# Giving the shared rotary key its own projection tile, a duplicated one, instead of a place in the gate tile

## What was changed

The rotary key leaves the gate tile, which becomes 36 columns wide (`GATES` is 32 + 4), in its weights, in its transfer and in its splitting. A third tile `mkv 2` is added in each layer behind `mkv 1`; its 128 columns are `mkr` twice, so that its bank holds the rotary key on both halves of the partitions. The two copies of ScalarE go away; the turning reads this bank, and so does VectorE's product with the cosines, which releases it.

```diff
-        jobs += [("gB", l, h, 0) for h in range(H)] + [("mkv", l, j) for j in range(2)]
+        jobs += [("gB", l, h, 0) for h in range(H)] + [("mkv", l, j) for j in range(3)]
...
         def width(job):
-            return P
+            return GATES if job[0] == "gba" else P
...
-                for j in range(2):
+                for j in range(3):
                     tile("mkv", j)
...
-                def swap_halves(src, dst, *names):
+                def swap_halves(job, dst, *names):
+                    ps = bank(*job)
                     for n in range(4):
                         m = n ^ 1
-                        ins = a(dst[32 * n:32 * n + 32, :], src[32 * m:32 * m + 32, 0:S], ACT.Copy)
+                        ins = a(dst[32 * n:32 * n + 32, :], ps[32 * m:32 * m + 32, 0:S], ACT.Copy)
...
                 await_split("gba", l)
-                for half in range(2):
-                    a(kr[ROPE * half:ROPE * half + ROPE, :], bank("gba", l)[ROPE:P, 0:S], ACT.Copy)
                 a(graw, bank("gba", l)[0:GATES, 0:S], ACT.Copy).then_inc(release("gba", l), 1)
...
-                swap_halves(kr, tmp[:, 0, :], "kr_rot", l)
+                await_split("mkv", l, 2)
+                swap_halves(("mkv", l, 2), tmp[:, 0, :], "kr_rot", l)
...
                 dve.wait_ge(*after("kr_rot", l))
-                link(v.tensor_tensor(kr[:, :], kr[:, :], cosT, ALU.mult))
+                v.tensor_tensor(kr[:, :], bank("mkv", l, 2)[:, 0:S], cosT, ALU.mult).then_inc(release("mkv", l, 2), 1)
+                dve.wait_ge(*read("mkv", l, 2))
...
-    cut["gba"] = np.concatenate([cut["gb"], cut["pad"], cut["ga"], cut["pad"], cut["mkr"]], -1)
+    cut["gba"] = np.concatenate([cut["gb"], cut["pad"], cut["ga"]], -1)
+    cut["mkv"] = np.concatenate([cut["mkv"], cut["mkr"], cut["mkr"]], -1)
```

More of the change, by code:

```diff
@@ L1572, in turn_queries @@
                     act.wait_ge(*((after("kr", l), after("ckv_norm", l, 1))[h] if h < 2 else after("qr_sb", l, h - 2)))
-                    swap_halves(bank("qr", l, h), tmp[:, h % 2, :], "qr_rot", l, h)
+                    swap_halves(("qr", l, h), tmp[:, h % 2, :], "qr_rot", l, h)
                 for n in range(1, len(LEVELS)):
```

## The computation

```python
proj = rmsnorm(x, norm_gain) @ w_in
(gq, gk, gv, gb, ga, gz, mq, mkv, mkr, mz, lx, lz) = jnp.split(proj, offsets, axis=-1)
...
beta = jax.nn.sigmoid(gb)
g = -jnp.exp(gdn_a_log) * jax.nn.softplus(ga + gdn_dt_bias)
...
def apply_rope(t, cos, sin):
    half = t.shape[-1] // 2
    rot = jnp.concatenate([-t[..., half:], t[..., :half]], axis=-1)
    return (t * cos + rot * sin).astype(t.dtype)
k_pe = apply_rope(mkr[:, :, None, :], cos, sin)
```

## Where the time went without the edit

| | |
|---|---|
| median of 3 runs | 2172.05 us (2171.11 to 2173.21) |
| profiled execution, its own time | 2171.11 us |
| its span in the profile | 2169.3 us |
| TensorE busy with matmuls | 2074.1 us, 96% |
| VectorE busy | 1246.3 us, 57% |
| ScalarE busy | 884.3 us, 41% |
| GpSimd busy | 603.7 us, 28% |
| mean granted TensorE clock | 0.977 of full speed |
| chain that ended last | TensorE 74%, VectorE 19%, ScalarE 4% |

### Its profile

The page is one execution under the profiler, slowest core; times in us unless marked ns, Lnnn a source line. Parts: engine busy times, 40 slices in busy tenths (PEclk is TensorE's granted clock), DMA queues, the critical chain, the costliest instruction groups (busy, mean ns, idle before and its releaser), DMA issues.

```text
span 2169.3 us, 27911 instructions
## 1 busy us (share of the span) xinstructions
PE 2074.1 (96%) x10896; PEld 1530.6 (71%) x10896; DVE 1246.3 (57%) x1988; ACT 884.3 (41%) x1412; POOL 603.7 (28%) x280
## 2 busy tenths in 40 slices
PE   8999999998999999999999899999999998989997
PEld 6667874756768775667786666677877776767776
DVE  4688945547678955456668733435145875254342
ACT  4432355333432345333455333445235633144531
POOL 2323430233314421134343200123433331002252
PEclk9999999998999999998999999999999999999998
DMA  6223321232323231132322012112232210111132
GB/s 221 83 97 107 112 78 49 68 136 97 102 78 117 78 102 59 59 116 83 117 88 70 30 41 68 49 49 102 97 116 78 88 50 21 59 49 39 63 113 87
DMA packets 47907, 179.98 MB, mean 83 GB/s; under 512 B 5696, under 2 KB 6336, under 8 KB 46370
## 3 DMA queue, kind: packets, MB, share of 16 engines
q1 hardware_dynamic: 47650, 178.07, 24.0%
q10 hardware_dynamic: 128, 0.13, 0.0%
HBM read 163.50 MB, written 14.68 MB: 82 GB/s over the span
## 4 chain that ended last, share of the span: by engine, by line
PE 74%; DVE 19%; ACT 4%; issue 2%; DMA 1%; DVEq 0%; POOL 0%; ACTq 0%
PE bank L595 13%; PE bank L604 13%; PE bank L609 12%; PE bank L712 4%; PE bank L866 4%; PE bank L724 2%; PE bank L1104 2%; PE bank L1084 2%; PE bank L795 1%; PE bank L640 1%; PE bank L809 1%; DVE arena L1877 1%; DVE arena L1881 1%; DVE arena L1879 1%; PE bank L732 1%
## 5 line engine op out<-in xcount | busy, mean ns | idle before, releaser
L2420 POOL TENSOR_TENSOR w_lo<-wraw,w_hi 128x1024 fp32r<-128x1024 f32 x220 | 546.8, 2487 | 1414.2 <-ACT w_hi L1174 1414.2
L1174 ACT ACTIVATE w_hi<-wraw 128x1024 fp32r<-128x1024 f32 x220 | 232.9, 1058 | 664.2 <-PE bank L609 430.4
L595 PE MATMUL bank<-h_hi,w_hi 128*128 128x512 f32 x1568 | 406.0, 401 | 1.1 <-ACT h_hi L1198 1.1
L604 PE MATMUL bank<-h_lo,w_hi 128*128 128x512 f32 x1568 | 388.8, 390 | 0.2
L609 PE MATMUL bank<-h_hi,w_lo 128*128 128x512 f32 x1536 | 379.5, 389 | 0.0
L595 PEld LDWEIGHTS bank<-h_hi,w_hi 128*128 128x128 f32 x1568 | 291.8, 189 | 90.2 <-issue 31.0
L604 PEld LDWEIGHTS bank<-h_lo,w_hi 128*128 128x128 f32 x1568 | 294.4, 188 | 63.8 <-DVE h_lo L1716 1.7
L609 PEld LDWEIGHTS bank<-h_hi,w_lo 128*128 128x128 f32 x1536 | 288.4, 188 | 59.8
L712 PE MATMUL bank<-arena,wdir 128*128 128x512 f32 x256 | 114.7, 599 | 1.3 <-DMA wdir<-in_w_direct 1.3
L866 PE MATMUL bank<-arena,wdir 128*128 128x512 f32 x208 | 101.2, 619 | 0.0
L2326 DVE TENSOR_TENSOR bank<-bank,con 128x128 f32<-128x128 f32 x64 | 19.2, 300 | 135.8 <-PE bank L1090 134.7
(11 more groups left out here) (388 smaller groups left out, 3163.9 us busy)
## 6 DMA issues: line engine op xcount, KB each, us to landing
wraw<-in_w_split SPq DMA_DIRECT2D x220, 512.0 KB, 3.2
wdir<-in_w_direct SPq DMA_DIRECT2D x44, 512.0 KB, 3.2
x_park<-arena SPq DMA_DIRECT2D x3, 2048.0 KB, 6.3
arena<-x_park SPq DMA_DIRECT2D x3, 2048.0 KB, 8.1
hg_park<-arena SPq DMA_DIRECT2D x2, 2048.0 KB, 8.8
arena<-hg_park SPq DMA_DIRECT2D x2, 2048.0 KB, 8.2
arena<-bias_rows SPq DMA_DIRECT2D x2, 1792.0 KB, 7.4
arena<-in_xT SPq DMA_DIRECT2D x2, 1024.0 KB, 7.0
```

The lines of the kernel that those rows point to most:

```text
L595: mm(ps[0:wd, 0:S], hi[:, k, :].bitcast(F32R), h_hi[:, k, :].bitcast(F32R), start=k == 0 and not begun, stop=False)
L604: ins = mm(ps[0:wd, 0:S], hi[:, k, :].bitcast(F32R), h_lo[:, k, :].bitcast(F32R), start=False, stop=bool(parts) and k == KT - 1)
L1174: a(w_hi[:, n % 2, 0:f].bitcast(F32R), wraw[:, n % 2, 0:f], ACT.Copy).then_inc(hi_done, 1)
L2420: nc.gpsimd.tensor_tensor(w_lo[:, n % 2, 0:f].bitcast(F32R), wraw[:, n % 2, 0:f], w_hi[:, n % 2, 0:f], ALU.subtract).then_inc(lo_done, 1)
```

## Measured

The edit cost 0.62% of the run time.

| | before | changed |
|---|---|---|
| median | 2171.73 us (2171.11 to 2173.21, 4 runs) | 2185.35 us (2183.3 to 2187.74, 4 runs) |
| ratio, with its 95% interval | | 1.0062 [1.0045, 1.0080] |
| span in the profile | 2169.3 us | 2182.6 us |
| mean granted TensorE clock | 0.977 | 0.975 |

The change made the kernel 13.6 us slower.

A forecast was written before the change was run, and what follows sets the result against it. The prediction took TensorE as the bound up to the end of mkv 1, then a chain through ScalarE. 5.44 - 0.49 - 0.16 = 4.8 us a layer, 9.6 for both, gave 2181.6 us, between 2178.5 and 2184.5.

The forecast's parts named there:

- The tile, 5.44 us a layer, with 0.65 given back: 24 added matmuls cost 3 x 1.81 us; the mkv 1 copy (0.49) and faster turning copies (0.16) come back, leaving 4.8.
- TensorE's idle 3.1 us don't absorb the tile.: Ahead of the column sums: turning must wait for the new bank, so TensorE's idle 3.1 us stand behind the tile.
- a recovery in the sums of layer 1: Layer 1's column sums, 6.25 us at clock 0.72, could reach full clock after less idle time, giving 1.7 us back.
- The gate of the column sums: Ahead of the column sums: TensorE was said to wait 3.1 us for ScalarE's five squares.
- The late bank of the last qk product: VectorE must read this bank before the last qk product starts; free before the squares finish, so no further cost.
- The narrow gate tile brings nothing: At the gate tile: matmuls still stream 512 tokens and the vanished copies are off the chain, so nothing comes back.

## Afterwards

### Why the direction and the terms for work were right and the size too small

**Main cause.** The key tile was put last before the turning, so that ScalarE, VectorE and then TensorE wait for its bank. The matmuls themselves cost little there: with the tile added at this place and nothing waiting for it, the kernel took 2173.42 us, 1.4 more than before (2172.03), as more than half of the tile fell into time in which TensorE had been idle. With the tile moved ahead of the two `mkv` tiles, and the turning done beside them, it took 2174.34. As changed it took 2185.35 and, measured again, 2186.1. About 12 of the 13.6 us are the price of the wait and of what follows from it, not of 48 more matmuls.

**The tile, 5.44 us a layer, with 0.65 given back.** Right. The trace has three blocks of 1.81 to 1.83 us, and the column sums start 4.8 us later in each layer, counted from the start of the `mkv` tiles. A tile at a place where TensorE is never idle, beside the gate tile, cost 11.4 us for two layers, against 10.9 of matmul time.

**"TensorE's idle 3.1 us don't absorb the tile."** Right, and the largest lever of the case: as changed, TensorE was still idle for 1.05 and 1.22 us ahead of the sums of layer 0. Where the turning did not wait for the tile, that idle time was gone from the trace and the sums started 2.3 us later instead of 4.8.

**The granted clock, of which the prediction saw only a chance of gain.** This is the step that failed. The forecast 2181.6 us had no term for the clock; the only change of clock that was weighed was a recovery in the sums of layer 1, worth 1.7 us, if the idle time ahead of them got shorter. In fact TensorE stopped twice there, for 1.05 and 1.2 us in each layer, and the sums ran below full clock in both layers instead of one: 6.10 us for 4.56 in layer 0, 6.06 for 6.25 in layer 1. The start of layer 1's attention took 1.6 us more, at 0.54 of the full clock instead of 0.76. Together this is 1.5 - 0.2 + 1.6 = 2.9 us. With two layers of 4.8 it makes 12.5 of the 13.3 us between the two traces. The narrow gate tile adds 0.3; the other 0.5 us, a balance of smaller shifts, is not assigned, and most of it was there before the first `mkv` tiles. It is no accident of single runs: in all three traces in which the turning waits for the last tile (two of the changed kernel, one with the gate tile wide again) the sums took 6.06 to 6.24 us in both layers and the start of layer 1's attention 5.10. In both kernels whose TensorE never stopped ahead of the sums these took 4.56 in both layers, and in all five kernels without the late wait that start took 3.44 to 3.49.

The Trainium skill, "TensorE: Matmul & The Clock Gate", section Terms, puts the penalty of a throttled stretch at its time multiplied by the share of the clock that is withheld. By that rule 0.76 of the clock over 7 us loses (1 - 0.76) x 7 = 1.7 us (an estimate); the trace comes near it, with 1.54 us in the sums of layer 0.

What no run separates is which of the two stops lowers the clock, and why the start of layer 1's attention, 150 us later, is hit as well. A stop is not enough by itself: with 3.1 us of idle time ahead of them, the sums of the kernel before ran at full clock in layer 0 and at 0.76 in layer 1, and with one stop of 1.2 us ahead of them, where only the rotation was moved, they took 4.53 us in both layers.

**The gate of the column sums.** The prediction had them wait for ScalarE's five squares. That was wrong, though it left the number unharmed, as both paths run through the turning. The sums take the bank of the first `kk` product, and VectorE reads that bank only after its rotation of the key. With only the rotation moved behind the `kk` steps in the kernel before, the time from the products to the sums fell from 7.09 to 5.14 us and the kernel took 2170.13 us, 1.9 less. The wait table had named the squares for the matmuls, because they ended within 0.1 us of VectorE's read; for the weight loads of the same sums it named VectorE's read, with 3.3 us, and the prediction did not use that row.

**The late bank of the last qk product, "should cost nothing more".** The last `qk` product takes the bank that the new tile fills, so it starts only when VectorE has read that. Right for the chain, since the sums waited longer still. But it made a second stop of TensorE, 1.05 us, that had not been there, and whether that stop had its part in the low clock behind it is open.

**The narrow gate tile brings nothing.** Right, and slightly worse than nothing: 24 matmuls of 36 columns took 5.57 us, three blocks of 1.86, where 128 columns took 5.44. With the tile made wide again the changed kernel took 2185.87 us, beside 2186.1.

**The range.** 2178.5 to 2184.5 us left room for 3 us on either side, while 25 runs of the unchanged kernel spread from 2169.59 us at a mean clock of 0.978 to 2176.93 at 0.972. A sum of durations taken at full clock needs a range wide enough for two or three stretches of 1.5 to 1.7 us to appear or vanish.

### What to carry to other kernels

Ask of added work what will wait for it before asking what it takes: 48 matmuls cost 1.4 us where nothing waited for them, 2.3 ahead of the other tiles of their stage, 11.4 where TensorE was busy throughout, and 13.6 as the last thing before a chain through three engines. A producer that others wait for goes ahead of the tiles that need less work behind them. And when two engines end a wait within 0.1 us of each other, look up which bank the waiting instruction takes and what its weight load waited for, as the wait table names only one engine for each instruction.

### What the hardware showed that was not expected

- A matmul with fewer weight columns was not faster: 36 columns took 1.86 us for eight, 128 columns 1.81, both with 512 tokens streaming. Only the weight load got shorter, 112 ns instead of 188, and it runs beside the matmuls.
- In a kernel that keeps TensorE 96% busy, stops of 1 to 3 us were in some cases followed by a low clock, and so went with a loss beyond their own length. The ten matmuls of the column sums took 4.53 to 4.56 us at full clock and 6.06 to 6.25 where it was low for a part of them. They were low behind two stops of 1.05 and 1.2 us in six cases of six, behind one of 3.1 us in two of four, behind one of 1.2 us in none of two, and without a stop in none of four.
